# Layer norm of the input in feature layout, with token moments spread by products, in a fused decoder layer

**Trace summary.** The page is one execution under the profiler, slowest core; times in us unless marked ns, Lnnn a source line. Parts: engine busy times, 40 slices in busy tenths (PEclk is TensorE's granted clock), DMA queues, the critical chain, the costliest instruction groups (busy, mean ns, idle before and its releaser), DMA issues.

```text
span 1563.9 us, 21217 instructions; the slowest of 8 cores (1555.5 to 1563.9 us)
## 1 busy us (share of the span) xinstructions
PE 1396.9 (89%) x6804; PEld 596.7 (38%) x6804; DVE 719.3 (46%) x1151; ACT 782.1 (50%) x1235; POOL 80.6 (5%) x156
## 2 busy tenths in 40 slices
PE   4879998899889989898999998899899999997995
PEld 2324443344323444344432344344442234443442
DVE  6643555442654454624454345553344233545234
ACT  3446666133466774513356667341336657656133
POOL 0000000000000000000000000000000000000000
PEclk9889998999999999899999999999999999999998
DMA  7807668787652858798481275878847117565871
GB/s 141 146 3 126 118 113 166 152 145 154 103 132 55 147 99 149 153 154 178 82 166 54 50 139 109 150 150 151 175 78 146 35 28 133 110 111 107 155 139 54
DMA packets 38044, 186.00 MB, mean 119 GB/s; under 512 B 4641, under 2 KB 4769, under 8 KB 21042
## 3 DMA queue, kind: packets, MB, share of 16 engines
q0 software_dynamic: 21888, 152.18, 55.7%
q1 hardware_dynamic: 15762, 32.16, 6.6%
q10 hardware_dynamic: 288, 0.30, 0.1%
HBM read 321.33 MB, written 15.47 MB: 215 GB/s over the span
## 4 chain that ended last, share of the span: by engine, by line
PE 72%; ACT 10%; DVE 8%; issue 6%; DMA 3%; DVEq 0%; ACTq 0%; SPq 0%; POOLq 0%
PE psb L393 49%; PE psb L565 4%; PE psb L612 4%; PE psb L534 3%; PE psb L403 2%; PE psb L537 2%; DMA ws<-wstream 2%; ACT AR L892 2%; ACT Sbf L812 1%; PE psb L576 1%; DVE Sst L1043 1%; PE psb L546 1%; DVE xin L995 1%; PE psb L459 1%; PE psb L593 1%
## 5 line engine op out<-in xcount | busy, mean ns | idle before, releaser
L393 PE MATMUL psb<-Rb,ws 128*128 128x512 bf16 x2160 | 497.1, 383 | 20.9 <-ACT TMP L758 10.2
L393 PE MATMUL psb<-AR,ws 128*128 128x512 bf16 x2048 | 467.0, 383 | 19.4 <-DVE R L1273 10.1
L393 PEld LDWEIGHTS psb<-Rb,ws 128*128 128x128 bf16 x2160 | 208.7, 98 | 285.0 <-issue 54.6
L393 PEld LDWEIGHTS psb<-AR,ws 128*128 128x128 bf16 x2048 | 200.1, 99 | 273.2 <-issue 43.2
L892 ACT ACTIVATE AR<-psb 128x1024 bf16<-128x1024 f32 (+3 forms) x160 | 141.7, 894 | 93.2 <-PE psb L537 92.2
L919 ACT ACTIVATE TMP<-psb 128x512 f32<-128x512 f32 x128 | 73.6, 595 | 213.7 <-PE psb L393 207.8
L1290 POOL DMA_DIRECT2D ws<-wstream x152 | 80.4, 529 | 1433.7 <-PE psb L393 1276.6
L1257 DVE TENSOR_TENSOR AR<-TMP 128x512 bf16<-128x512 f32 x128 | 86.0, 689 | 112.9 <-ACT TMP L919 112.9
L565 PE MATMUL psb<-AR,V 128*128 128x512 bf16 (+3 forms) x320 | 88.0, 357 | 33.1 <-DVE AR L1191 14.2
L841 ACT ACTIVATE AR<-R 128x512 bf16<-128x512 f32 x64 | 40.2, 628 | 150.5 <-DVE R L1273 77.7
L534 PE MATMUL psb<-AR,KT 128*128 128x512 bf16 (+3 forms) x320 | 87.7, 357 | 4.5 <-DVE TMP L1179 4.5
(11 more groups left out here) (151 smaller groups left out, 1415.8 us busy)
## 6 DMA issues: line engine op xcount, KB each, us to landing
ws<-wstream POOLq DMA_DIRECT2D x132, 1024.0 KB, 8.7
AR<-x SPq DMA_DIRECT2D x16, 512.0 KB, 11.2
out<-TMP SPq DMA_DIRECT2D x32, 256.0 KB, 3.7
ws<-wstream POOLq DMA_DIRECT2D x8, 768.0 KB, 10.0
R<-h_spill SPq DMA_DIRECT2D x24, 256.0 KB, 4.6
ws<-wstream POOLq DMA_DIRECT2D x8, 512.0 KB, 5.1
ws<-wstream POOLq DMA_DIRECT2D x4, 800.0 KB, 7.1
h_spill<-TMP SPq DMA_DIRECT2D x12, 256.0 KB, 6.7
```

The lines of the kernel that those rows point to most:

```text
L393: ins = e.matmul(T[key][0:m, :], wv[:, kc, col0:col0 + m], rhs[kc], start=(kc == 0), stop=(kc == n - 1))
```

**Starting point.**

| | before |
|---|---|
| median of 3 runs | 1565.4 us (1564.14 to 1602.45) |
| profiled execution, its own time | 1565.76 us |
| its span, slowest core | 1563.9 us (all cores 1555.5 to 1563.9) |
| TensorE busy | 1396.9 us, 89% |
| ScalarE busy | 782.1 us, 50% |
| VectorE busy | 719.3 us, 46% |
| DMA | 186.00 MB, mean 119 GB/s |
| mean granted TensorE clock, 8 cores | 0.965 to 0.968 |

**Computes.**

```python
def reference(x, positions, ...):                       # x: (8, 2048, 1024) float32
    h = layer_norm(x, ln_in_g, ln_in_b)                 # over the 1024 features of a token
    # token_mixer: one input projection of h, split among
    #   gated linear attention (4 heads, chunks) and
    #   latent attention (8 heads, causal softmax), each gated, then one output projection
    mix = token_mixer(h, ...)
    h = layer_norm(ALPHA * h + mix, ln1_g, ln1_b)
    ff = jnp.square(jax.nn.relu(h @ w_ff1)) @ w_ff2     # hidden width 4096
    return layer_norm(ALPHA * h + ff, ln2_g, ln2_b)
```

**Modification.** x is also given to the kernel by features (x_features). For groups 1 to 3 VectorE still takes the token moments from x by tokens, in two tiles at a time. It then writes mean and reciprocal deviation on the diagonals of 128x128 blocks, and TensorE multiplies these by a matrix of ones, which leaves each token's value on all partitions. VectorE subtracts and multiplies on the copy by features; there are no transposes for these groups, and h in fp32 is made in place. Group 0 is transposed as before. The first block of weights is asked for when the first tile of x is in (before: all four), the second when all are in. In attention the exp tiles have 8 places, the products for the denominators are made for four key blocks together, behind the next score tile, and the steps that follow from them (spreading, logarithm, scaling of the output) come one or two key blocks later.

```diff
-PT = [17, 0, 2, 36]
+PT = [17, 0, 2, 36, 28, 30, 32, 34]
 ...
         def p_done(g, bi):
-            if kt >= nkt - 2:
+            if kt >= nkt - 4:
                 return T.full('sum', g, p)
-            return p_used, sum(4 * (2 * i + 1) for i in range(g)) + p * (nkt // 2 - 1) + kt // 2 + 1
+            return p_used, sum(4 * i for i in range(g)) + p * g + kt // 4 + 1
 ...
-            def x_transposes(g, chunks):
-                for c in chunks:
-                    key = ('xt', g, c)
-                    claim(*key)
-                    for tt in range(4):
-                        pe.wait_ge(x_norm, 4 * g + tt + 1)
-                        ins = e.transpose(T[key][:, tt * P:(tt + 1) * P], XA[:, tt, c * P:(c + 1) * P], IDENT)
-                    ins.then_inc(T.fills(*key), 1)
+            def x_moments(g):
+                pe.wait_ge(x_diag, g)
+                for i, key in enumerate((('xmean', g), ('xrstd', g))):
+                    claim(*key)
+                    e.matmul(T[key], ONESF[:, :], XIN[:, 2 + i, :], start=True, stop=True).then_inc(T.fills(*key), 1)
 ...
+                def denominators(bi):
+                    p, k4 = bi // nkt, bi % nkt - 3
+                    if k4 == 0:
+                        claim('sum', g, p)
+                    for k in range(k4, k4 + 4):
+                        if k >= 4 * g:
+                            pe.wait_ge(p_masked, 16 * g + 4 * p + k - 4 * g + 1)
+                        for hl in range(2):
+                            quad, m, first = (64 * hl + 32 * (k % 2), 32, k < 2) if g else (64 * hl, 64, k == 0)
+                            qk = P * max(k - 4 * g, 0)
+                            ins = e.matmul(T[('sum', g, p)][quad:quad + m, qk:TG], ONES[:, 0:m], AR[:, PT[(p * nkt + k) % 8] + hl, qk:TG],
+                                           start=first, stop=(k >= nkt - 2 if g else k == 3))
+                    ins.then_inc(T.fills('sum', g, p) if k4 == nkt - 4 else p_used, 1)
 ...
                 for bi, (p, kt) in enumerate(blocks):
                     if bi + 1 < len(blocks):
                         score(*blocks[bi + 1])
+                    if bi and bi % 4 == 0:
+                        denominators(bi - 1)
 ...
-                    if p > 0 and kt in (1, 2 if g == 0 else 3):
-                        spread_sums(p - 1, int(kt > 1))
+                    if p > 0 and kt in (2, 3 if g == 0 else 4):
+                        spread_sums(p - 1, int(kt > 2))
+                denominators(len(blocks) - 1)
 ...
+                        if (hf, q) == (1, 0) and g + 1 < NG:
+                            x_moments(g + 1)
                     for q in range(4):
-                        if hf == 1 and q < 2 and g + 1 < NG:
-                            x_transposes(g + 1, range(4 * q, 4 * q + 4))
 ...
+            def x_diagonals(g):
                 dve.wait_ge(x_var, 4 * g + 4)
-                e.tensor_scalar(XA[:, tt, :], XA[:, tt, :], LST[:, tt, 12:13], LST[:, tt, 14:15], ALU.subtract, ALU.mult).then_inc(x_norm, 1)
+                for i in range(2):
+                    for tt in range(4):
+                        ins = e.tensor_scalar(XIN[:, 2 + i, tt * P:(tt + 1) * P], IDENT, LST[:, tt, 12 + 2 * i:13 + 2 * i], None, ALU.mult)
+                ins.then_inc(x_diag, 1)
+
+            def x_normalise(g, c):
+                dve.wait_ge(xt_in, 64 * g)
+                dve.wait_ge(*T.full('xmean', g))
+                ins = e.tensor_tensor(XF[:, c, :], XF[:, c, :], T[('xmean', g)], ALU.subtract)
 ...
+                e.tensor_tensor(XF[:, c, :], XF[:, c, :], T[('xrstd', g)], ALU.mult).then_inc(x_norm if c < 7 else T.empties('xrstd', g), 1)
 ...
                     if g == 0:
 ...
                     else:
-                        out = h_slot(c)
-                        dve.wait_ge(merged, 8 * g)
-                        dve.wait_ge(rope_kept, 48)
-                    e.tensor_scalar(out, T[('xt', g, c)], pvc(PV_LNIN_G + c), pvc(PV_LNIN_B + c), ALU.mult, ALU.add).then_inc(T.empties('xt', g, c), 1)
+                        e.tensor_scalar(XF[:, c, :], XF[:, c, :], pvc(PV_LNIN_G + c), pvc(PV_LNIN_B + c), ALU.mult, ALU.add).then_inc(h_made, 1)
 ...
-                        if hf == 1 and j % 4 == 3 and g + 1 < NG:
-                            x_normalise(g + 1, j // 4)
+                        if hf == 1 and j == 1 and g + 1 < NG:
+                            x_diagonals(g + 1)
+                        if hf == 1 and j >= 5 and g + 1 < NG:
+                            for c in {5: (0,), 7: (1,), 9: (2,), 11: (3,), 12: (4,), 13: (5,), 14: (6,), 15: (7,)}.get(j, ()):
+                                x_normalise(g + 1, c)
 ...
-            for tt in range(4):
-                pool.wait_ge(x_in[tt], 16)
 ...
+                    if i < 2:
+                        for tt in ((0,), (1, 2, 3))[i]:
+                            pool.wait_ge(x_in[tt], 16)
 ...
+                        if tt >= 2:
+                            sp.wait_ge(x_var, 4 * g + tt - 1)
+                    e.dma_start(out=x_tile(g, tt), in_=x_d[g * TG + tt * P:g * TG + (tt + 1) * P, :]).then_inc(x_in[tt], 16)
+                    if g and tt == 1:
+                        for q in range(4):
+                            e.dma_start(out=XF[:, 2 * q:2 * q + 2, :], in_=xt_d[2 * q * P:(2 * q + 2) * P, g * TG:(g + 1) * TG].rearrange("(a p) t -> p a t", p=P)).then_inc(xt_in, 16)
```

More of the change, by code:

```diff
@@ L195, in plan_psum @@
                     T.tile(('o', g, p), 4, 2)
-                if kt == 1:
-                    T.tile(('sum', g, p), 6)
+            T.tile(('sum', g, p), 6)
             for hl in range(2):
@@ L237, in plan_psum @@
                     T.ring(('f1', g, hf, q, jl), 'F', F)
+                if (hf, q) == (1, 0) and g + 1 < NG:
+                    T.tile(('xmean', g + 1), 6)
+                    T.tile(('xrstd', g + 1), 7)
             for c in range(8):
-                if hf == 1 and c in (0, 2) and g + 1 < NG:
-                    for cx in range(2 * c, 2 * c + 4):
-                        T.ring(('xt', g + 1, cx), 'F', F)
                 T.ring(('f2', g, hf, c), 'FC'[1 - hf], (F, C)[1 - hf])
@@ L249, in build_program @@
     x_d = nc.dram_tensor("x", [SEQ, D], F32, kind="ExternalInput").ap()
+    xt_d = nc.dram_tensor("x_features", [D, SEQ], F32, kind="ExternalInput").ap()
     pos_d = nc.dram_tensor("pos", [1, SEQ], I32, kind="ExternalInput").ap()
@@ L279, in build_program @@
         ONES = sb("ONES", [P, 128], BF16)
+        ONESF = sb("ONESF", [P, 128], F32)
         PV = sb("PV", [P, NPV], F32)
@@ L307, in build_program @@
         x_var, x_rstd, x_norm = sem("x_var"), sem("x_rstd"), sem("x_norm")
+        xt_in, x_diag, h_made = sem("x_features_in"), sem("x_diagonals_ready"), sem("h_fp32_ready")
         h_ready = sem("h_bf16_ready")
@@ L331, in build_program @@
         XA = AR[:, 20:36, :].bitcast(F32).rearrange("p (t h) n -> p t (h n)", t=4)
+        XF = AR[:, 20:36, :].bitcast(F32).rearrange("p (c h) n -> p c (h n)", c=8)
         def pvc(col):
@@ L361, in gate_slot, with x_tile, x_normal @@
             return TMP[:, 4 + c % 6, :] if c % 6 < 4 else XIN[:, c % 6 - 2, :]
-        def h_slot(c):
-            return TMP[:, 4 + c, :] if c < 4 else XIN[:, c - 4, :]
+        def x_tile(g, tt):
+            return XIN[:, 2 * (tt % 2):2 * (tt % 2) + 2, :].rearrange("p a b -> p (a b)") if g else XA[:, tt, :]
+        def x_normal(g, c):
+            return (x_norm, 4 + 7 * (g - 1) + c + 1) if c < 7 else T.done('xrstd', g)
         def r_slot(c):
@@ L552, in pe_program @@
                         score(*blocks[bi + 1])
+                    if bi and bi % 4 == 0:
+                        denominators(bi - 1)
                     r = kt - 4 * g
                     q0 = P * max(r, 0)
-                    pt = PT[bi % 4]
+                    pt = PT[bi % 8]
                     if r >= 0:
@@ L729, in h_in_bf16 @@
                 for c in range(8):
-                    act.wait_ge(*T.full('xt', g, c))
-                    if g and c == 0:
+                    if g:
+                        act.wait_ge(*x_normal(g, c))
                         act.wait_ge(*T.full('f1', g - 1, 1, 3, 3))
-                    e.activation(Rb[:, c, :], T[('xt', g, c)], AF.Identity, bias=pvc(PV_LNIN_B + c), scale=pvc(PV_LNIN_G + c)).then_inc(h_ready, 1)
+                    else:
+                        act.wait_ge(*T.full('xt', 0, c))
+                    e.activation(Rb[:, c, :], XF[:, c, :] if g else T[('xt', 0, c)], AF.Identity, bias=pvc(PV_LNIN_B + c), scale=pvc(PV_LNIN_G + c)).then_inc(h_ready, 1)
             def rope_sines(k, sine, cosine):
@@ L888, in act_program @@
                     act.wait_ge(*T.full('s', g, p, kt))
-                    if bi >= 4:
-                        act.wait_ge(*p_done(g, bi - 4))
-                    pt = PT[bi % 4]
+                    if bi == 4:
+                        for k in range(4):
+                            act.wait_ge(h_kept[k], 32 * g)
+                    if bi >= 8:
```

(51 more changed lines are left out.)

**Forecast.** TensorE, busy for 89% of the span, was taken to bound the kernel. From 1565.4 us, boundaries -20, start -3, attention -4 and extra reads +2 gave 1540 us, range 1529 to 1556 us.

**Effect.** The edit saved 1.4% of the run time.

| | before | after |
|---|---|---|
| median of 4 runs | 1566.09 us | 1544.16 us (1541.12 to 1547.36) |
| ratio after / before | | 0.9864, 95% interval 0.9828 to 0.9900 |
| profiled execution: span of the slowest core | 1563.9 us | 1539.3 us |
| span of the fastest core | 1555.5 us | 1519.1 us |
| TensorE busy, slowest core | 1396.9 us | 1375.0 us |

The kernel is 1.4% faster.

A forecast was written before the change was run, and what follows sets the result against it.

The forecast's parts named there:

- Boundaries between groups: Between two groups, three times: two fp32 products replace transposes and waits for VectorE; about 6.5 us a boundary, 20 us in all.
- Start: First product: weights asked for 6 us earlier let products follow ScalarE but delay x tiles and transposes; 3 us gained.
- The row of the forecast: At the start, the first product waits 5.7 us for weights while ScalarE makes the bf16 input.
- Attention: Denominator sums eight at a time: up to 7 us over 40 lots, counted as 4 us gained.
- masks and late reciprocals: In attention, sums no longer cover mask waits on masked tiles and first group's reciprocals start later; 4 us counted, not 7.
- More reads: Extra 6 MB of reads fall in the stage with the heaviest weight stream; 2 us lost.
- its way to be slower: Read burst starves weights and a late x tile stops VectorE in first up-projections; 15 us a boundary, about 1583 us.

**Why the prediction was right, and where its terms were not.**

The forecast was 1540 us from 1565.4, that is 25 us less; measured were 21 us less (1544.16 us, ratio 0.9864). **The main cause of the measured gain is that TensorE no longer transposes the input between the up- and down-projections, nor waits for VectorE there (15.5 us on the slowest core, 27 us on a core without late positions), and that the denominators of attention come in half as many lots, at a better place (12 us). The gain would have been some 18 us more, had not the change made two small transfers late, the constants and the positions.** With the positions and the constants asked for ahead of x, the same change takes 1525.6 us, 0.9746 of the time before.

- **Boundaries between groups, forecast -20 us: the mechanism was right, the term too small, and a loss on the same stretch was not foreseen.** Removed were transposes that took 3.9 us a boundary at TensorE, and waits of 2.1 and 3.4 us for VectorE. The forecast set 1.0 to 1.8 us against them for two fp32 products, and 1 us for a VectorE that comes late. The products took 1.79 us, the upper of the two, and VectorE delayed them by at most 0.2 us, though it was busy 3.9, 8.2 and 6.0 us more in the three stretches. That makes 7.5 us a boundary, 22 to 23 in all. On a core without late positions the three stretches from feed-forward to attention fell by 11.3, 5.4 and 10.5 us, 27 in all; on the slowest core by 15.5 us. The 4 to 5 us beyond the working are not traced to rows. The granted clock of the stretches was 0.96, 0.98 and 0.97 before (core 7) and 0.97, 0.98 and 0.98 after (core 4), which may hold part of it.
- **Start, forecast -3 us: the wrong sign.** The step was that weights asked for earlier let the products follow ScalarE and delay only the x tiles a little. What they delayed was two small transfers (128 and 34 KB) that stand behind the x tiles on SyncE's queue, one of them the identity that every transpose needs; the weights come on another queue and ran beside them. It was there at 21.0 to 26.7 us; before, the transposes began at 13.0 to 16.8 us. With the old start put back alone the kernel took 1537.96 us, 6 us less than the changed one. With the weights left early and the constants fetched before x, the transposes began at 13 to 17 us, and two of three runs took 1535.7 and 1537.6 us (the third 1545.3). The first products came at 22.9 to 26.9 us, against 20.7 to 26.6 with the old start: the forecast's 3 us of gain are not there even so. The row of the forecast, a first product that waits 5.7 us for weights, came from one core; on four others of the same trace the first product came 3.6 to 5.1 us earlier, without that wait. It was no price for the eight.
- **Attention, forecast -4 us: the mechanism was right, the size a third.** Four sum products side by side show 0.40 us, of which the forecast called half a change of shape; that gives 0.2 us saved for each lot of eight and 8 us over 40 lots, where it wrote up to 7. By the distance between the neighbours' starts, two lots of four cost 0.84 us and one of eight 0.55 us: 0.29 us saved, forty times, 11.6 us. Of the 0.29 us, 0.19 are the saved lot, as the forecast had it; 0.10 are the new place between a score tile and a product with V, which it priced at nothing. It then took back 3 us for masks and late reciprocals, but the wait for masks rose by 1.5 us only (14.2 to 15.7). With the attention part alone on the kernel before, the time went from some 1567 to 1554.9 us, and attention itself from 273.2 to 259.8 us. The Trainium skill, page "TensorEngine Tiling (Array Packing)", section "Key Properties", says that changing the tiling mode drains TensorE. The runs agree that the change costs time: with the eight sums in the old place but in one lot they cost 0.65 us, 0.19 less than in two lots, though the products are the same.
- **More reads, forecast +2 us: the weights did not suffer, something smaller did.** Behind the start TensorE waited for weights 0.4 us in the whole program (1.4 before). But the positions for the rope tables were asked for behind 2 MB of x by features and the last x tiles, and SyncE held back these last tiles until VectorE had freed their places: on core 1 the request went out at 279.6 us, before at 247.2. On four cores they took over 20 us to land, VectorE stood still for 8 us, and TensorE then waited 13.7 to 15.8 us, not 4.7. With the positions fetched first, and nothing else changed, the wait was 4.7 to 7.8 us and the time 1536 to 1537 us. The forecast had named a VectorE stopped by a late x tile as its way to be slower. The x tile stopped VectorE for 1.1 to 3.1 us on those cores; the long stop came one transfer later. The Trainium skill, page "DMA: Bandwidth & Descriptors", section "Queues, rings and completion order", says that each DMA engine consumes the descriptors of a queue in their order. The start agrees: there moving the two small transfers ahead on their queue was enough. For the positions no run separates the place on the queue from the late request.

So the total was right by luck. Without the two losses the same change takes 1525.6 us, below the forecast range of 1529 to 1556 us: attention and boundaries gained some 16 us more than their 24, and start and positions, forecast as 1 us of gain together, lost 18.5.

**What to carry to other kernels.**

Before you let a large transfer start earlier, or add one, list the small transfers behind it on its queue, and who waits for them in order: here 256 KB of positions and an identity matrix cost 18.5 us, more than the change gained in attention. Do the same for a wait that you add to the engine that issues the transfers: all that stands behind it in its program is asked for later. Look at all cores, not only at the slowest, both when you take a price from a row and when you read the result: where two losses differ from core to core, mending either leaves a core on which the other sets the time. Price a short lot of products in another shape by the distance between the starts of its neighbours, with and without it, not by its busy time.

**What the runs showed that I had not expected.**

- Two fp32 products of 128x128 by 512 columns took 1.79 us together, about 0.9 us each and two records in the trace each, while a bf16 product of that size is paced at 0.216 us (96 in 20.7 us).
- The same eight sum products cost 0.65 us between a product with V and a score tile, and 0.55 us between a score tile with its 64-row products and a product with V, where there is a change of shape already.
- The loss by the positions fell on four of eight cores only (13.7 to 15.8 us against 4.7), and on which four changes from one execution of the same kernel to the next. By the spans, the four long cores of the changed kernel were 1, 3, 5, 6, then 0, 3, 5, 7, then 0, 2, 5, 7, then 1, 3, 4, 6: each time one of every pair 0 and 1, 2 and 3, 4 and 5, 6 and 7, by 11.8 to 23.8 us. With the old start it was 1, 2, 5, 6, again one of each pair. The kernel before shows the same at its start, where the first product comes at 25.4 to 26.8 us on cores 1, 2, 4, 7 and at 20.4 to 21.9 us on the others. This points to something that two neighbours share and get unequally; what it is, no run shows.
